# A decoder layer on eight cores: order of ACT's copies in the attention stage, and the places of four adaLN blocks

### Which function is being tuned?

```python
mod = silu(c) @ w_ada + b_ada          # six vectors per sequence: shift, scale, gate, twice
u = layer_norm(x) * (1 + sc1) + sh1
q, k, v, glu_a, glu_b, gate_a, gate_b = split(u @ w_in)
attn = sliding_window_attention(rope(q), rope(k), v, sinks)   # window 128, 16 q heads, 4 kv heads
conv = silu(layer_norm(causal_depthwise(glu_a * sigmoid(glu_b), width 31)))
merged = sigmoid(gate_a) * (attn @ w_br_attn) + sigmoid(gate_b) * (conv @ w_br_conv)
x = layer_norm(ALPHA * x + g1 * (merged @ w_out))
u2 = layer_norm(x) * (1 + sc2) + sh2
x = layer_norm(ALPHA * x + g2 * ((silu(u2 @ w_gate) * (u2 @ w_up)) @ w_down))
```

### What does the change do?

Three edits:

1. On ACT, the copy of the turned output of unit 2m-1 stands ahead of both halves of the next pair's exponentials, no longer between them.
2. Of the three adaLN blocks of a query group, the second goes into step 5 of its eight, no longer step 6.
3. The adaLN block `(2, 7)` that stood between the first q projection and the first scores stands behind the first scores, on PE and on DVE, and takes a bank of 6 and 7 instead of the next of all eight.

```diff
@@ pieces
-        for k, n in enumerate((2, 6, 7)):
+        for k, n in enumerate((2, 5, 7)):
             steps[8 * i + n].append(MIDDLE[3 * i + k])
@@ pe_program
-            def early(*key):
+            def early(*key, among=ALL):
                 if key in EARLY:
-                    ada_cols(*EARLY[key], ALL)
+                    ada_cols(*EARLY[key], among)
...
             release("q", 0)
-            early("q", 0)
...
             scores(0)
+            early("q", 0, among=(6, 7))
             for m in range(NU // 2):
                 turn_p(2 * m)
@@ act_program
             for m in range(NU // 2):
                 turned_p(2 * m)
                 turned_p(2 * m + 1)
+                turned_o(2 * m - 1)
                 if m + 1 < NU // 2:
                     exps(m + 1, 0)
-                turned_o(2 * m - 1)
-                if m + 1 < NU // 2:
                     exps(m + 1, 1)
                 gates(2 * m)
                 turned_o(2 * m)
@@ dve_program
             convs("q", 2)
-            early("q", 0)
...
             biggest(0, 0)
             biggest(0, 1)
+            early("q", 0)
```

### What did one profiled run look like?

How to read it: one execution, slowest core, us unless ns; L and a number is a source line. 1 busy time by engine, 2 the same in 40 slices (tenths; PEclk the granted TensorE clock), 3 DMA queues, 4 the chain that set the end, 5 groups by cost and what they waited for, 6 DMA issues and landing times.

```text
span 2179.9 us, 33562 instructions; the slowest of 8 cores (2167.4 to 2179.9 us)
## 1 busy us (share of the span) xinstructions
PE 1961.5 (90%) x13924; PEld 1150.1 (53%) x13972; DVE 789.2 (36%) x1461; ACT 435.2 (20%) x789; POOL 91.0 (4%) x173
## 2 busy tenths in 40 slices
PE   1239899767889999999989999999999999999997
PEld 1225567445556666654446666545666644566543
DVE  2343455666632221237851111232111134211178
ACT  2311222454551111103660000000000000000012
POOL 1100000000000000000000000000000000000000
PEclk9989999998999999999999999999999999999999
DMA  9996566368464485585356897234394333533522
GB/s 194 218 186 106 113 129 122 68 108 133 77 125 99 78 146 99 87 153 193 136 116 117 161 193 171 46 70 85 71 152 82 66 63 54 103 70 72 97 98 116
DMA packets 50822, 249.24 MB, mean 114 GB/s; under 512 B 10120, under 2 KB 19848, under 8 KB 23056
## 3 DMA queue, kind: packets, MB, share of 16 engines
q0 software_dynamic: 28304, 171.97, 46.4%
q1 hardware_dynamic: 22368, 75.12, 11.0%
HBM read 393.51 MB, written 30.88 MB: 195 GB/s over the span
## 4 chain that ended last, share of the span: by engine, by line
PE 74%; DVE 10%; DMA 9%; issue 3%; ACT 3%; DVEq 0%; POOL 0%; SPq 0%; ACTq 0%; POOLq 0%
PE quad L616 58%; PE quad L703 6%; DMA ring<-wa 3%; PE quad L931 2%; PE quad L835 2%; DMA xs<-xin 2%; DVE tW L1499 1%; PE quad L715 1%; ACT P L1078 1%; PE quad L626 1%; DVE sx L1381 1%; DVE XR L1621 1%; DMA XP<-gluD 1%; ACT mergedT L1175 1%; DMA woR<-wo 1%
## 5 line engine op out<-in xcount | busy, mean ns | idle before, releaser
L616 PE MATMUL quad<-mergedT,ring 128*128 128x384 bf16 x4224 | 692.0, 327 | 7.0 <-ACT mergedT L1175 6.0
L616 PEld LDWEIGHTS quad<-mergedT,ring 128*128 128x128 bf16 x4224 | 413.3, 98 | 282.4 <-issue 11.9
L616 PE MATMUL quad<-ring,hT 128*128 128x512 bf16 x1128 | 247.4, 379 | 1.3
L616 PE MATMUL quad<-uT,ring 128*128 128x384 bf16 x1344 | 221.8, 327 | 0.0
L616 PEld LDWEIGHTS quad<-ring,hT 128*128 128x128 bf16 x1152 | 112.7, 98 | 135.7
L616 PEld LDWEIGHTS quad<-uT,ring 128*128 128x128 bf16 x1344 | 131.9, 98 | 87.9 <-issue 1.7
L626 PE MATMUL quad<-csT,ring 128*128 128x17 bf16 x1536 | 47.1, 173 | 116.2 <-ACT uT L1024 55.0
L703 PE MATMUL quad<-uT,ring 128*128 128x384 bf16 (+2 forms) x863 | 149.5, 332 | 0.1
L1578 DVE TENSOR_TENSOR hT<-quad,tA 128x384 bf16<-128x384 f32 x66 | 36.8, 557 | 306.3 <-PE quad L616 299.6
L1578 DVE TENSOR_TENSOR hT<-quad,tB 128x384 bf16<-128x384 f32 x66 | 36.8, 557 | 299.6 <-PE quad L616 299.6
L1200 ACT ACTIVATE tA<-quad 128x384 f32<-128x384 f32 x66 | 32.5, 492 | 557.6 <-PE quad L616 557.6
(11 more groups left out here) (204 smaller groups left out, 1869.4 us busy)
## 6 DMA issues: line engine op xcount, KB each, us to landing
ring<-w POOLq DMA_DIRECT2D x75, 1024.0 KB, 11.1
ring<-wa POOLq DMA_DIRECT2D x48, 1024.0 KB, 17.8
ring<-wgt POOLq DMA_DIRECT2D x16, 1024.0 KB, 12.1
xs<-xin SPq DMA_DIRECT2D x10, 1024.0 KB, 14.3
XS<-xin SPq DMA_DIRECT2D x9, 1024.0 KB, 5.0
x1D<-XS SPq DMA_DIRECT2D x9, 1024.0 KB, 4.0
XR<-x1D SPq DMA_DIRECT2D x9, 1024.0 KB, 7.2
ring<-wbr POOLq DMA_DIRECT2D x8, 1024.0 KB, 10.7
```

Source lines behind the costliest of these rows:

```text
L616: ins = e.matmul(out, lhsT=lhsT, rhs=rhs, start=(i == 0), stop=(i == len(pairs) - 1))
```

### What were the times without the change?

| | us |
|---|---|
| median of 3 runs | 2189.99 |
| lowest and highest | 2184.68, 2190.02 |
| the profiled execution, its own time | 2181.45 |
| its span, slowest core | 2179.9 |
| spans of the eight cores | 2167.4 to 2179.9 |
| PE busy | 1961.5 (90% of the span) |
| DVE busy | 789.2 (36%) |
| ACT busy | 435.2 (20%) |
| POOL busy | 91.0 (4%) |

### Did it help?

The kernel needs nearly the same time, 0.45% less.

The change makes the kernel faster by 0.45%: the ratio of the times, changed over before, is 0.9955, its 95% interval 0.9938 to 0.9972. That is 9.8 us (6.1 to 13.6) of a median of 2187.34; the changed kernel took 2174.4 to 2180.5 us, median 2177.6. The profiled execution took 2176.58 us.

The account below looks back on a forecast made before the run. In the attention stage's 18 pairs PE idles 54 us, waiting mainly for ACT's copy and DVE's rotated q. Terms 5.4 + 4.1 + 2.2 + 1.4 = 13.1 us off 2189.99 gave 2176.9 us, range 2164 to 2188.

Parts of the forecast that it names:

- The moved copy in ordinary pairs: Pairs 1, 2, 5, 6, 9, 10: `values` starts 1.70 us earlier, DVE's normalization keeps 0.9 each, 5.4 us in all.
- Pair 3, 2.5 us: Pair without projections: second `values` starts at about 441.2 instead of 443.69, a gain of 2.5 us.
- Pairs 7 and 11, 0.8 each: Pairs without projections or statistics: gain between 0 and 1.7, taken as 0.8 us each because exponentials bind the second unit.
- Pair 4, 1.4 us: First pair of a group, with a table load of 1.28 us in ACT's way: gain of 1.4 us, between 0.8 and 2.1.
- Gate pairs, 1.4 us in all: Pairs 12 to 16, carrying gate projections that ACT also drains: gains 0.4, 0.1, 0.6, 0.4 and -0.1, sum 1.4 us.
- The block in step 5 costs nothing: adaLN block moved from step 6: its 1.0 us of PE is covered by a 2.63 us wait for rotated q; cost 0.
- The block behind the scores costs and wins nothing: adaLN block moved behind the first scores, where PE idles 5.55 us: both places covered, 0, at most 0.3 us gained.
- a rival in which less idle time lets it rise: Attention stage: some or all half-clock losses vanish too, gain up to 13 + 11 = 24 us, time 2166; chance 0.15.
- The rival of late exponentials: ACT in the stage: the copy, waiting for PE's transposes, holds back ready exponentials; 8 us slower, 2198; chance 0.08.

Follow-up runs that it names:

- The early table: Changed kernel plus one exponential of a constant right behind ACT's square root in pair 3, so the exponentials' table loads early; ratio 0.9945 to the kernel before.
- the extra matmuls: Changed kernel plus eight matmuls of 384 columns, result overwritten, ahead of the adaLN block in steps 5, 13 and 21; ratio 0.9938 to the kernel before.

### Why was the prediction right, and where it missed?

It said 2176.9 us, from a gain of 13.1. The time came out at 2177.6, but that closeness is luck: the forecast started from a median of 2189.99 that turned out as 2187.34 with more executions, and this hid most of the 3.3 us by which the gain of 9.8 falls short. The interval of the ratio alone does not tell 9.8 from 13.1; the stage does, 9.2 us in one profile and 9.5 in the other. The direction and the chain of waits in the ordinary pairs were right, the clock was not.

- *The moved copy in ordinary pairs, 0.9 us each, because DVE's normalization can move up only by its idle 0.93 us:* right. Pair 2 by itself lasts 9.07 us (copy alone, from 10.02), pair 1 11.42 (from 12.31). `values` no longer waits; L821 waits 0.59 us for L1412 instead, inside the 0.5 to 1 that was named, and the projection behind even-step blocks 2.1 us, as named.
- *Pair 3, 2.5 us:* right by mechanism. In the changed kernel's profile the masks start at 436.64 and the second `values` at 443.87, 7.23 us apart, and 9.71 before (433.98 to 443.69), so 2.48 us were won up to there. The row and the transposes behind it then ran at half clock (1.89 us instead of 1.05 for the row), and 0.9 us went again. *Pairs 7 and 11, 0.8 each and the block's 0.8:* pair 11 got it (15.3 to 13.5), pair 7 did not (14.6 to 14.4), at a granted clock of 0.70 instead of 0.80. The reason given, that the exponentials bind the second unit, is only part of it: its transposes wait 1.81 us (pair 7) and 2.65 us (pair 11) for DVE's normalized output, and then `values` 1.00 and 0.79 us for ACT.

```profile
433.98 1.03 PE L762 MATMUL quad<-mk,identb 128*128 128x256 bf16 x8 [2.63 <-DVE qT L1402]
...
436.64 1.03 PE L761 MATMUL quad<-mk,identb 128*128 128x256 bf16 x8 [1.82 <-DVE mod L1223]
...
443.87 0.40 PE L805 MATMUL quad<-vb,PT 128*128 128x65 bf16 x8 [0.90 <-ACT qT L1098]
```

(The first line is of the kernel before, the others of the changed one.)

- *Pair 4, 1.4 us:* too high. The step overlooked that the copy would now stand ahead of the table load; 0.8 us on the cores with the full clock. The early table shows the rest.
- *Gate pairs, 1.4 us in all:* pairs 13 and 14 won 0.1 and 0.8 for a forecast of 0.1 and 0.6. Pair 12 won 1.4 instead of 0.4, its clock rising from 0.90 to 0.98. Pair 16 lost 1.7; it contains stretches of 2 us in which PE waited for nothing that the profile shows (2.27 us at 587.92 on the slowest core), and they wander between pairs 15 and 16 from core to core. What they are stays open.
- *The block in step 5 costs nothing:* right; the masks follow the `values` ahead of them by 3.48 us in both kernels (430.50 to 433.98, 433.16 to 436.64) with the block between. *The block behind the scores costs and wins nothing:* right, 0.9993 (0.9984 to 1.0003).
- *The clock:* this is the term that was mis-sized. The forecast held it equal in every pair and gave a chance of 0.15 to a rival in which less idle time lets it rise. That rival's count was off: by the table of pairs eight more than pair 9 lie below 0.95, with pairs 0 and 17, and pair 11 (0.73 over 15.28 us) spent more time at half clock than pair 9, 8.3 against 6.7 us. The half-clock time of the stage did not change in total (34 us before, 34 and 36 after), but it moved: pair 9 won 2.0 us instead of 0.9, pair 5 lost 0.55 instead of winning 0.9, pair 7 lost 1.4 of its share. Against the terms of the forecast (with the block's 0.8 us counted in pairs 2, 6 and 10, where it now runs) the pairs differ by +1.1 in pair 9 and +1.0 in pair 12, and by -0.9, -1.0, -1.45, -1.4, -0.5 and -1.6 in pairs 3, 4, 5, 7, 8 and 16; the others make +1.2, 0.7 of it in pair 15. That is -3.5, and the missing 0.4 to 9.2 - 13.1 = -3.9 is that medians of pairs don't add up to the median of the sums. Not all of it is clock: pair 16 ran at 1.00 in both, and of pair 4's 1.0 the table load has 0.6. The pairs in which the clock fell otherwise than before (3, 5, 7, 8, 9, 12 and the rest of pair 4) make -2.5, as an estimate from these differences.

The rule of the Trainium skill ("TensorE: Matmul & The Clock Gate", Part 1) that the lower level is the default and activity lifts it agrees with the extra matmuls (36 to 21 us at half clock), but the conclusion that I drew from it, that a fuller engine can only win, does not: with the copy alone PE was fuller and half-clock time went up, from 34 to 44 us. Its other rule, that ACT's queue is strictly first in, first out (same page, on the array's architecture), agrees with pair 4, where a table load that needs nothing from PE started only behind the copy, which had waited 0.39 us for PE. The rival of late exponentials did not come in: L794 waits for L1078 only in pair 0.

Not tested: the gaps in pairs 15 and 16, why the clock falls in one of two pairs with the same work and the same waits, and whether the extra matmuls won by filling idle time or partly by shifting what follows.

### What carries over to other kernels?

When a wait is taken away, look for the engine that had an idle gap of its own beside it: the gain per turn is that gap (0.93 us here), not the wait (1.54). A small piece of work that is put "somewhere" in a pipeline costs by the buffer that it takes from its neighbour; moving such pieces by one step, to where the buffer had long been read, was worth as much (0.9949 to 0.9904, 10.9 us of the stage) as the whole change. And in a stage with gaps of 0.6 to 2.7 us, forecasts of a few microseconds need a margin for the clock: here the same work at the same waits cost 11.4 or 12.9 us.

### What did the runs show of the hardware beyond expectation?

- Removing idle time from TensorE's stage can raise its time at 1.2 GHz (with the copy alone PE's idle time fell from 44 to 34 us, and its time at half clock rose from 34 to 44), and adding matmuls whose result nobody reads can make the stage shorter (187.6 to 181.4 us).
- The places of the half clock are the same on most cores and in two profiles of one kernel, but not on all: in the first profile of the changed kernel pair 3 lasts 12.6 to 12.8 us on five cores and 14.0 to 14.1 on three. An edit elsewhere moves them: with the extra matmuls in pairs 2, 6 and 10 they were gone from pairs 5 and 13 on most cores, with the early table in pair 3 from pair 9.
- A table load of 1.28 us right behind another instruction delays the next function by little more than itself: 451.85 to 453.15.
